# A hybrid encoder block on eight cores: how the value weights, a Fourier table and the casts of the MLP weights are laid around the projection

## The diff under test

The value columns of w_in are loaded as float32 by SyncE's queue, behind the first tile of x and g_mix and ahead of tiles 1 and 2, into a staging tile; ScalarE and VectorE cast one half each. The casting loads of the other three parts start once the value columns have landed. The small operations that prepare the Fourier table move to the start, and with them groups 4 to 7 of its phases and sines (blocks 32 to 63), which are stored to DRAM and loaded back into MB at the start of the attention. Groups 0 to 3 are made at the end of the projection, and the waits for both halves move to the first "y" unit that reads them. The 16 casts of w_up are issued behind the last tile of the projection, ahead of those of w_out and w_down.

```diff
+    mb_s = nc.dram_tensor("mb_s", [128, 32 * 128], BF16).ap()
...
+        vst = at("vst", [128, KC, 512], F32, KT_O + 16384)
+        MBq = at("MBq", [128, 32, 128], BF16, KT_O + 8192)
+        PHq = [at("PHq%d" % i, [128, 8, 128], I32, H_O + 8192 + 4096 * i) for i in range(2)]
...
+        def phase_buf(q):
+            return PHq[q % 2] if q < 4 else PH[q - 4]
+
+        def phases(e, q):
+
+            if q == 4:
 
                 e.wait_ge(s_xnA, NT)
-            if c >= 4:
-                e.wait_ge(s_MB, c - 3)
+            elif q in (2, 3):
+                e.wait_ge(s_MB, q - 1)
+            b0 = 8 * ((q + 4) % 8)
             for i in range(8):
-                e.scalar_tensor_tensor(out=PH[c % 4][:, i, :], in0=kp[:], scalar=row[:, 8 * c + i:8 * c + i + 1], in1=offt[:], op0=ALU.mult, op1=ALU.add).then_inc(s_phs, 1)
+                e.scalar_tensor_tensor(out=phase_buf(q)[:, i, :], in0=kp[:], scalar=row[:, b0 + i:b0 + i + 1], in1=offt[:], op0=ALU.mult, op1=ALU.add).then_inc(s_phs, 1)
...
+        def sines(e, q):
+
+            e.wait_ge(s_ph, q + 1)
+            dst = MBq if q < 4 else MB
+            e.activation(out=dst[:, 8 * (q % 4):8 * (q % 4) + 8, :], in_=phase_buf(q)[:], func=AF.Sin, scale=SC4096, bias=nbias[:, 0:1]).then_inc(s_MB, 1)
@@ a_sync @@
                 e.dma_start(out=gmix[:], in_=gmix_d.partition_broadcast(128)).then_inc(s_gm, 16)
+                for i in range(4):
+                    e.dma_start(out=vst[:, 2 * i:2 * i + 2, :], in_=win_d[256 * i:256 * i + 256, 1024:1536].rearrange("(k p) n -> p k n", p=128)).then_inc(s_val, 16)
                 load_x(1)
                 load_x(2)
...
                 for t in range(3, NT):
                     load_x(t)
+                    if t == 4:
+                        e.wait_ge(s_MB, 4)
+                        e.dma_start(out=mb_s[:, :], in_=MBq[:].rearrange("p b n -> p (b n)")).then_inc(s_mbst, 16)
@@ a_pool @@
-                wsrc = win_d.rearrange("(k p) n -> p k n", p=128)
-                for q, c0 in ((2, 1024), (0, 0), (1, 512), (3, 1536)):
-                    e.dma_start(out=win_sb[:, :, c0:c0 + 512], in_=wsrc[:, :, c0:c0 + 512]).then_inc(s_win[q], 16)
...
-                usrc = wup_d.rearrange("(k p) (a i c) -> k a p i c", p=128, a=2, c=128)
-                udst = wup_s.rearrange("i p (a k c) -> k a p i c", a=2, k=KC)
-                e.wait_ge(s_xnA, 4)
-                for kc in range(KC):
-                    for a in range(2):
-                        e.dma_start(out=udst[kc, a], in_=usrc[kc, a]).then_inc(s_wupc, 16)
-
-                e.wait_ge(s_iotaF, 1)
+
+                e.wait_ge(s_val, 64)
+                wsrc = win_d.rearrange("(k p) n -> p k n", p=128)
+                for q, c0 in ((0, 0), (1, 512), (3, 1536)):
+                    e.dma_start(out=win_sb[:, :, c0:c0 + 512], in_=wsrc[:, :, c0:c0 + 512]).then_inc(s_win[q], 16)
+
+                e.wait_ge(s_iotaB, 1)
@@ zero and copy Qp of blocks 0 and 1 @@
                 e.wait_ge(s_xnA, NT)
+                usrc = wup_d.rearrange("(k p) (a i c) -> k a p i c", p=128, a=2, c=128)
+                udst = wup_s.rearrange("i p (a k c) -> k a p i c", a=2, k=KC)
+                for kc in range(KC):
+                    for a in range(2):
+                        e.dma_start(out=udst[kc, a], in_=usrc[kc, a]).then_inc(s_wupc, 16)
                 e.dma_start(out=wout_s[:, :], in_=wout_d[:, :]).then_inc(s_woutc, 16)
@@ a_tensor, before the first value product @@
-                                e.wait_ge(s_win[2], 16)
+                                e.wait_ge(s_vcD, 2)
+                                e.wait_ge(s_vcA, 2)
@@ a_scalar, behind hT of tile t (the three sines into WC and T2 stood at t == 26) @@
+                        if t == 0:
+                            for i in (2, 3):
+                                e.wait_ge(s_val, 64)
+                                e.activation(out=win_sb[:, 2 * i:2 * i + 2, 1024:1536], in_=vst[:, 2 * i:2 * i + 2, :], func=AF.Copy).then_inc(s_vcA, 1)
+                            e.wait_ge(s_prep, 18)
+                            for half in range(2):
+                                e.activation(out=WC[:, half * 128:(half + 1) * 128], in_=ci2[:, half, :], func=AF.Sin, scale=SC128, bias=nbias[:, 0:1]).then_inc(s_sin, 1)
+                            e.activation(out=T2[:], in_=t2_i[:], func=AF.Sin, scale=SC64, bias=nbias[:, 0:1]).then_inc(s_sin, 1)
+                            for q in range(4):
+                                sines(e, q)
@@ a_scalar, last pass @@
-                                        sines(e, oi // 2)
+                                        sines(e, 4 + oi // 2)
@@ a_vector (table_start holds the 18 small operations that stood in parts 12 to 17 of constants) @@
+                table_start()
+                phases(e, 0)
                 e.wait_ge(s_gm, 16)
                 scaled(0)
+                phases(e, 1)
                 for sp in range(NSP + 1):
                     for tt in range(4):
                         t = sp * 4 + tt
                         if t + 1 < NT:
                             scaled(t + 1)
+                        if t == 0:
+                            for i in (0, 1):
+                                e.wait_ge(s_val, 64)
+                                e.tensor_copy(out=win_sb[:, 2 * i:2 * i + 2, 1024:1536], in_=vst[:, 2 * i:2 * i + 2, :]).then_inc(s_vcD, 1)
+                            phases(e, 2)
+                            phases(e, 3)
...
+                                if n == 5:
+
+                                    e.wait_ge(s_mbst, 16)
...
-                                if sp == NSP and oi % 2 == 1:
-                                    phases(e, (oi + 1) // 2)
+                                if sp == NSP and oi in (1, 3, 5):
+                                    phases(e, 4 + (oi + 1) // 2)
...
                         if t == NT - 1:
-                            phases(e, 0)
+                            phases(e, 4)
@@ b_sync @@
+                e.wait_ge(s_proj, 12 * NSP)
+                e.wait_ge(s_mbst, 16)
+                e.dma_start(out=MB[:, 32:64, :].rearrange("p b n -> p (b n)"), in_=mb_s[:, :]).then_inc(s_mbld, 16)
@@ b_tensor (unit, and before the steps) @@
                     elif kind == "y":
+                        if i == 0:
+                            e.wait_ge(s_MB, 8)
+                        if i == 32:
+                            e.wait_ge(s_mbld, 16)
...
-                e.wait_ge(s_MB, 8)
@@ b_scalar @@
-                e.wait_ge(s_proj, 12 * NSP)
-                for c in range(4, 8):
-                    sines(e, c)
@@ b_vector @@
-                phases(e, 7)
```

More of the change, by code:

```diff
@@ L169, in build_program @@
         s_phs, s_ph, s_MB, s_G = sem("d_phs"), sem("d_ph"), sem("d_MB"), sem("d_G")
+        s_mbst, s_mbld = sem("d_mbst"), sem("d_mbld")
         s_qz, s_qp, s_qk, s_exp = sem("b_qz"), sem("b_qp"), sem("b_qk"), sem("b_exp")
@@ L189, in build_program @@
         s_iota0, s_iotaB, s_iotaF, s_const, s_lam, s_lame = sem("a_iota"), sem("a_iotaB"), sem("a_iotaF"), sem("a_const"), sem("a_lam"), sem("a_lame")
+        s_val, s_vcA, s_vcD = sem("a_val"), sem("a_vcA"), sem("a_vcD")
         s_pre, s_prep, s_sin, s_wfs, s_gm2 = sem("a_pre"), sem("a_prep"), sem("a_sin"), sem("a_wfs"), sem("a_gm2")
-        def phases(e, c):
-            if c == 0:
+        def phase_buf(q):
+            return PHq[q % 2] if q < 4 else PH[q - 4]
+        def phases(e, q):
+            if q == 4:
                 e.wait_ge(s_xnA, NT)
-            if c >= 4:
-                e.wait_ge(s_MB, c - 3)
+            elif q in (2, 3):
+                e.wait_ge(s_MB, q - 1)
+            b0 = 8 * ((q + 4) % 8)
             for i in range(8):
-                e.scalar_tensor_tensor(out=PH[c % 4][:, i, :], in0=kp[:], scalar=row[:, 8 * c + i:8 * c + i + 1], in1=offt[:], op0=ALU.mult, op1=ALU.add).then_inc(s_phs, 1)
[L202 to L208, removed]
+                e.scalar_tensor_tensor(out=phase_buf(q)[:, i, :], in0=kp[:], scalar=row[:, b0 + i:b0 + i + 1], in1=offt[:], op0=ALU.mult, op1=ALU.add).then_inc(s_phs, 1)
+            e.wait_ge(s_phs, 8 * (q + 1))
+            e.tensor_single_scalar(out=phase_buf(q)[:], in_=phase_buf(q)[:], scalar=4095, op=ALU.bitwise_and).then_inc(s_ph, 1)
+        def sines(e, q):
+            e.wait_ge(s_ph, q + 1)
+            dst = MBq if q < 4 else MB
+            e.activation(out=dst[:, 8 * (q % 4):8 * (q % 4) + 8, :], in_=phase_buf(q)[:], func=AF.Sin, scale=SC4096, bias=nbias[:, 0:1]).then_inc(s_MB, 1)
         def projection():
@@ L234, in a_sync @@
                     load_x(t)
+                    if t == 4:
+                        e.wait_ge(s_MB, 4)
+                        e.dma_start(out=mb_s[:, :], in_=MBq[:].rearrange("p b n -> p (b n)")).then_inc(s_mbst, 16)
             def a_pool(e):
                 e.iota(iota_i[:], pattern=[[1, 128]], base=0, channel_multiplier=-1).then_inc(s_iota0, 1)
```

(32 more changed lines are left out.)

## The computation

```python
def reference(x, g_mix, w_in, ..., g_subln, w_ft, w_out, g_ffn, w_up, w_conv, b_conv, w_down, g_final):
    # x (8, 4096, 1024); one layer
    h = rmsnorm(x, g_mix)
    z = h @ w_in                       # 1024 x 2048: q 512, k 512, v 512, u 512 columns
    o_da = diff_attention(q, k, v, lam, slopes)      # 4 heads, 2 x 64 wide, ALiBi, no mask
    o_da = rmsnorm(o_da, g_subln, 1e-5) * (1.0 - lambda_init)
    o_ft = fourier_mix(u, w_ft)        # Re(2-D DFT over positions and group channels), then a 128 x 128 map
    x = x + concatenate([o_da, o_ft]) @ w_out
    h = rmsnorm(x, g_ffn)
    up = centred_dwconv(h @ w_up, w_conv, b_conv)    # w_up 1024 x 5632
    gate, val = up[..., :2816], up[..., 2816:]
    x = x + (silu(gate) * val) @ w_down              # w_down 2816 x 1024
    return rmsnorm(x, g_final)
```

## Baseline

| | before |
|---|---|
| time, median of 3 (lowest, highest) | 2546.03 us (2542.80, 2798.42) |
| the profiled execution: time, span of its slowest core | 2545.22 us, 2543.7 us |
| TensorE (PE) matmuls busy, share of the span | 2427.1 us, 95% |
| ScalarE (ACT), VectorE (DVE), GpSimd (POOL) busy | 67%, 51%, 12% |
| share of the chain that ended last: PE, ACT, DMA | 85%, 8%, 1% |
| one Exp of an attention step (L663), mean of 512 | 1113 ns |
| one masking of a group of phases (L203), mean of 8 | 694 ns |
| PE idle, 0 to 480 us, the longest: value columns of w_in; first xn; first Exp | 15.4, 10.0, 7.7 us |

### One profiled run, no edit

One profiled execution on the slowest core, in us unless ns is written; L12 is line 12 of the kernel. 1 busy time (PEld: TensorE's weight loads), 2 busy tenths in 40 slices (PEclk: granted clock), 3 DMA queues, 4 the chain that ended last, 5 costly groups with the idle time before them and its releaser, 6 DMA issues.

```text
span 2543.7 us, 56675 instructions; the slowest of 8 cores (2536.0 to 2543.7 us)
## 1 busy us (share of the span) xinstructions
PE 2427.1 (95%) x20560; PEld 1623.2 (64%) x20560; DVE 1309.3 (51%) x2808; ACT 1694.5 (67%) x2137; POOL 306.6 (12%) x304
## 2 busy tenths in 40 slices
PE   5999799999999999999999899999999999999997
PEld 2445466666666666666666584857676675858484
DVE  2454444434443444434443584756666574848483
ACT  3443699999999999999999553545444453535352
POOL 1111000000000000000000130312212130303030
PEclk9999899999999999999999899999999999999999
DMA  9998900000000000022210441424233332424141
GB/s 169 142 145 85 116 10 14 12 12 14 12 12 14 14 12 12 12 53 51 85 43 2 148 145 66 158 83 142 100 132 110 112 122 104 146 82 146 64 150 42
DMA packets 126877, 196.63 MB, mean 77 GB/s; under 512 B 74704, under 2 KB 87632, under 8 KB 125264
## 3 DMA queue, kind: packets, MB, share of 16 engines
q1 hardware_dynamic: 75008, 163.63, 20.5%
q0 software_dynamic: 51600, 29.36, 9.8%
HBM read 191.39 MB, written 44.56 MB: 93 GB/s over the span
## 4 chain that ended last, share of the span: by engine, by line
PE 85%; ACT 8%; issue 3%; DVE 2%; DMA 1%; ACTq 0%; DVEq 0%; POOL 0%; POOLq 0%
PE pc L607 15%; PE pc L900 12%; PE pa L889 9%; PE pc L889 9%; PE pb L590 8%; PE pb L889 8%; PE pa L590 8%; ACT Eb L663 7%; PE pc L299 6%; PE pa L859 2%; PE pb L859 2%; PE pt L618 2%; PE pa L319 1%; PE pb L319 1%; DMA mixT<-w_in 1%
## 5 line engine op out<-in xcount | busy, mean ns | idle before, releaser
L607 PEld LDWEIGHTS pc<-VA,Eb 128*128 128x128 bf16 x8192 | 539.7, 98 | 219.0 <-issue 22.7
L607 PE MATMUL pc<-VA,Eb 128*128 128x129 bf16 x8192 | 646.4, 221 | 6.6 <-issue 2.8
L663 ACT ACTIVATE Eb<-pb,colb 128x1024 bf16<-128x1024 f32 x512 | 569.9, 1113 | 31.0 <-PE pb L590 24.3
L663 ACT ACTIVATE Eb<-pa,colb 128x1024 bf16<-128x1024 f32 x512 | 569.6, 1113 | 26.4 <-PE pa L590 18.1
L850 POOL TENSOR_TENSOR aT<-tgv 128x512 bf16<-128x512 f32 x176 | 223.9, 1274 | 829.5 <-ACT tgv L970 813.6
L590 PE MATMUL pa<-Qp,KT 128*128 128x512 bf16 x1024 | 304.5, 378 | 16.5 <-ACT Eb L663 7.9
L590 PE MATMUL pb<-Qp,KT 128*128 128x512 bf16 x1024 | 304.3, 378 | 16.3 <-ACT Eb L663 11.9
L900 PE MATMUL pc<-Wdn,aT 128*128 128x512 bf16 x1408 | 309.1, 379 | 6.6 <-DVE x L1054 5.5
L889 PE MATMUL pc<-mixT,wup 128*128 128x258 bf16 (+1 forms) x1920 | 242.1, 278 | 20.1 <-ACT mixT L955 10.0
L900 PEld LDWEIGHTS pc<-Wdn,aT 128*128 128x128 bf16 x1408 | 136.7, 98 | 168.5 <-issue 8.4
L889 PE MATMUL pa<-mixT,wup 128*128 128x258 bf16 (+1 forms) x1920 | 240.4, 277 | 0.0
(11 more groups left out here) (159 smaller groups left out, 2451.3 us busy)
## 6 DMA issues: line engine op xcount, KB each, us to landing
wup<-wup_s SPq DMA_DIRECT2D x176, 512.0 KB, 3.8
xt<-x SPq DMA_DIRECT2D x32, 512.0 KB, 8.2
x<-x SPq DMA_DIRECT2D x32, 512.0 KB, 3.6
y<-x SPq DMA_DIRECT2D x32, 512.0 KB, 2.6
wup_s<-w_up POOLq DMA_DIRECT2D x16, 704.0 KB, 16.5
y_s<-Yb SPq DMA_DIRECT2D x64, 128.0 KB, 1.7
Y<-y_s SPq DMA_DIRECT2D x16, 512.0 KB, 6.5
wdn_s<-w_down POOLq DMA_DIRECT2D x2, 2816.0 KB, 63.5
```

Of the source, the lines that this page charges most:

```text
L607: ins = e.matmul(acc_ap(idx), lhsT=Eb[:, si % 3, c, j * 128:(j + 1) * 128], rhs=VA[:, kt, h, :], start=(opens and idx % 3 == 0), stop=(clo ...
L663: e.activation(out=Eb[:, si % 3, :, :].rearrange("p c n -> p (c n)"), in_=ps[:, 0:1024], func=AF.Exp, bias=colb[:, h, a + 28:a + 29], scal ...
```

## A guess before measuring

The prediction took TensorE alone as the bound from 46.73 to 272.73 us, with changes only at start, seam and GpSimd's queue. Its terms, +6 - 13 + 13 = +6 us, gave 2552 us, range 2534 to 2582.

## Measured

Run time went up by 3.2%.

The changed kernel is slower: the ratio to the kernel before is 1.0323, 95% interval 1.026 to 1.0386, which is 82 us of 2546 (0.0323 x 2546); its two runs behind the ratio took 2612.13 and 2638.66 us, 66 and 93 us more than the kernel before.

A forecast was written before the change was run, and what follows sets the result against it.

The forecast's parts named there:

- The start: Kernel start, TensorE waiting for w_in's value columns: full rate near 53 us instead of 46.73, so 6 us lost.
- The seam: Between the projection's end and the first product with V: 4 us expected instead of 16.9, so 13 us won.
- GpSimd's queue: w_up casts, 16.5 us a pair, hold GpSimd until 368; Qp copy needed at 357: TensorE loses 11 us plus 2.
- the sum itself: Over the whole kernel, the three places added: +6 - 13 + 13 = +6 us, so 2552 us.
- The slow end of the range: Pairs of w_up casts on GpSimd keep 20.5 us, stall 42 us, time 2581 us; slower by over 2%: chance 0.06.

## Review

### Why the prediction was wrong

The main cause of the slowdown is that the casts of w_up were put behind the projection. With this part alone the kernel took 1.0176 times as long as the kernel before (45 us), and with the whole change but this part the ratio was 0.9995, against 1.0323 for the whole. The late casts cost through two waits. One is GpSimd's queue, in which the copy of Qp for the third attention block (block 2) stands behind them. The other is the stores of y_s: these are results of the Fourier work, which VectorE copies into two buffers (Yb) and SyncE stores to DRAM, and they now meet the casts of w_out and w_down that the w_up casts pushed back. With the Qp copies made by VectorE, and eight store buffers instead of two, both waits were gone and every cast was still late: the ratio was 1.0029 (that kernel also loads the table, w_conv and b_conv at other times). What causes the 7 us left was not tried.

- The start. The prediction said that the second value product would come at 38 us and full rate at 53, 6 us late. Measured on a core at full clock: 39.05, and 53.71 against 47.58, 6.1 us. This was right, and it is why a faster load of the value columns won nothing: ScalarE and VectorE make sines and phases ahead of the second tile.
- The seam. The prediction said 4 us from the last projection product to the first product with V instead of 16.9, so 13 won. It was 5.35 us, with half of the table made early, so the mechanism was right. But the 16.9 was a misreading of the chain: its row ends at 272.73 us, where the chain passes to VectorE, while TensorE worked on the projection until 276.17. The gap before was 13.3 us, and 7.9 were won. Start and seam were to give 7 us together; by these measures they give 2, and with the w_up casts back in front the change was worth 1 us (ratio 0.9995).
- GpSimd's queue. The prediction saw that a block's copy of Qp would stand behind the casts, and sized the wait at 11 us and 2 of restart, the 2 without a row. On core 0 the wait was 30.5 us, and 29.0 to 40.1 over the cores. The estimate of 16.5 us for each pair of casts was too low: they came every 18.5 us, so GpSimd was free at 383 and not at 368, and the copy was needed at 354.5 and not at 357. Two pairs came 26.1 and 24.5 us apart, while the loads of w_conv and b_conv were under way, which the change's own new wait in SyncE's queue had moved from before the casts into them; in the run with eight store buffers, where these were loaded at 227 us again, the pairs came every 17.6 us on one core ((373.92 - 250.97) / 7).
- The step that failed is the sum itself: it had no term for the casts of w_out and w_down. They stand behind those of w_up, so they ran from 382 us on instead of from 244. Before, they had landed by 320, ahead of the first store of the Fourier work at 335.6. Now that work was under way, and one store of 128 KB took 35.07 us instead of 1.7. Two buffers cover no such store, so VectorE and then TensorE waited: blocks 2 and 3 took 28.3 us longer on core 0, of which 20.8 are these waits. With w_out and w_down cast beside the projection instead, those two blocks were 27 us shorter, although that kernel lost more elsewhere. The missing term put the time out of the range: with the queue's wait at 30.5 us instead of 13 and nothing else altered, the prediction's sum is 2569.5 us, inside it.
- The slow end of the range, 2582 us, was made by stretching the one wait that was seen (to 42 us, where the prediction's own numbers give 41). With the four terms as measured on core 0, 6.1 for the start, -7.9 for the seam, 30.5 for the queue and 28.3 for the two blocks, the sum is 2546 + 57 = 2603 us; core 0's own span grew by 48.2, from 2543.7 to 2591.9. The 2612.13 us run, 9 us above the sum, has no trace; the slowest core counts, and waits for Qp of up to 40.1 us in the other execution make it likely, but don't show, that this is the rest. In the execution of 2638.66 us cores 4 and 5, the last to end, had a granted clock of 0.81 through most of the projection, whose cause was not sought.

The chance of being slower by over 2%, 0.06, was too small for a plan in which a whole batch of transfers is moved beside work that had been alone.

### What to carry to other kernels

A moved batch of DMAs takes its queue with it: list what stands behind it on the issuing engine, here a copy that TensorE needed at 354 us and that GpSimd could make at 383, and which later batches it pushes back. For every transfer in the stretch that becomes busy, ask how many buffers cover its new duration: two were enough for stores of 1.7 us, eight for stores of 50. A wait put into a queue for one transfer also holds the unrelated ones behind it, as the table's load did with w_conv and b_conv. A row of the chain ends where the chain leaves an engine, which need not be where the engine's work ends: 272.73 us by the chain and 276.17 on TensorE's own timeline here.

### What the runs showed of the hardware

How long a small transfer took differed with what ran beside it. Beside the w_up casts, and at first the load of b_conv, two stores took 8.4 us in the median (300 to 345 us on core 0 of the changed kernel, where the casting queue moved 3.18 MB in 12480 packets, 255 B each). Beside those of w_out and w_down it looked like this, from 425 to 465 us (packets, MB, share of 16 engines; then number, size and median time to landing):

```profile
q0 software_dynamic: 208, 4.24, 94.4%
...
y_s<-Yb SPq DMA_DIRECT2D x2, 128.0 KB, 19.0
```

There a packet has 20 KB on average (4.24 MB / 208), and in the 40 us before, the median of two stores was 44.2 us. Stores are issued by SyncE, casts by GpSimd. The Trainium skill, page "DMA: Bandwidth & Descriptors", section "Issuing engines are not separate DMA queues", says that transfers started by different engines run on the same 16 DMA engines and interleave; the 35.07 us store agrees. The same page, in "Queues, rings and completion order", says that a DMA engine takes turns between queues packet by packet; the longer stores beside larger packets fit that, but no run changed the packet size alone.

The pace of the casts differed too: with the loads of w_conv and b_conv under way (282 to 335 us on core 0), pairs of w_up casts came 26.1 and 24.5 us apart, and 16.9 us before and 15.1 us after that.
